# Moving the filler products, head norms and weight roundings within the attention units of a hybrid decoder kernel

**Trace summary.** How to read it: one execution, slowest core, us unless ns; L and a number is a source line. 1 busy time by engine, 2 the same in 40 slices (tenths; PEclk the granted TensorE clock), 3 DMA queues, 4 the chain that set the end, 5 groups by cost and what they waited for, 6 DMA issues and landing times.

```text
span 3219.3 us, 50875 instructions
## 1 busy us (share of the span) xinstructions
PE 3117.2 (97%) x19459; PEld 2847.0 (88%) x19459; DVE 1854.2 (58%) x4369; ACT 1027.8 (32%) x2117; POOL 901.3 (28%) x2061
## 2 busy tenths in 40 slices
PE   7999999899999999999999999998999999999999
PEld 7887777599999999999987777766999999999998
DVE  5676465655555555557467755647555555555663
ACT  4444344533111111115344433455321111111251
POOL 3111122505322324223322210333232333223231
PEclk8999999999999999999999999999999999999999
DMA  5211234512111111110221111336111121111111
GB/s 172 55 47 49 56 83 120 177 51 66 40 53 40 40 66 40 53 40 21 94 69 47 47 50 48 109 106 195 53 40 40 40 66 40 53 40 40 40 37 71
DMA packets 228570, 208.87 MB, mean 65 GB/s; under 512 B 36676, under 2 KB 207620, under 8 KB 226736
## 3 DMA queue, kind: packets, MB, share of 16 engines
q1 hardware_dynamic: 228328, 205.62, 21.1%
HBM read 173.96 MB, written 31.61 MB: 64 GB/s over the span
## 4 chain that ended last, share of the span: by engine, by line
PE 87%; DVE 8%; ACT 2%; issue 1%; POOL 1%; DMA 1%; SPq 0%; DVEq 0%; ACTq 0%
PE ps L923 25%; PE ps L925 24%; PE ps L924 24%; PE ps L1095 2%; PE ps L1066 2%; PE ps L1081 2%; POOL wlo L868 1%; PE ps L1038 1%; PE ps L1216 1%; PE ps L1290 1%; DVE lo L1943 1%; DVE att L2112 1%; DVE att L2101 1%; PE ps L1199 0%; PE ps L1031 0%
## 5 line engine op out<-in xcount | busy, mean ns | idle before, releaser
L868 POOL TENSOR_TENSOR wlo<-raw,whi 128x128 fp32r<-128x128 f32 (+3 forms) x1952 | 857.1, 478 | 1833.4 <-ACT whi L1483 1404.9
L923 PE MATMUL ps<-hi,wlo 128*128 128x344 f32 x2880 | 927.8, 322 | 10.0 <-POOL wlo L868 8.1
L925 PE MATMUL ps<-hi,whi 128*128 128x344 f32 x2880 | 922.3, 320 | 0.0
L924 PE MATMUL ps<-lo,whi 128*128 128x344 f32 x2880 | 921.6, 320 | 0.0
L923 PEld LDWEIGHTS ps<-hi,wlo 128*128 128x128 f32 x2880 | 544.4, 189 | 13.6 <-POOL wlo L868 8.6
L925 PEld LDWEIGHTS ps<-hi,whi 128*128 128x128 f32 x2880 | 543.5, 189 | 0.0
L924 PEld LDWEIGHTS ps<-lo,whi 128*128 128x128 f32 x2880 | 542.9, 188 | 0.6
L923 PE MATMUL ps<-whi,lo 128*128 128x512 f32 (+3 forms) x1056 | 413.4, 391 | 4.8 <-POOL wlo L868 4.3
L925 PE MATMUL ps<-whi,hi 128*128 128x512 f32 (+3 forms) x1056 | 390.3, 370 | 0.0
L924 PE MATMUL ps<-wlo,hi 128*128 128x512 f32 (+3 forms) x1056 | 388.7, 368 | 0.0
L2530 DVE TENSOR_TENSOR X<-X,ps 128x344 f32<-128x344 f32 x528 | 268.0, 511 | 184.7 <-PE ps L925 182.9
(11 more groups left out here) (325 smaller groups left out, 3873.6 us busy)
## 6 DMA issues: line engine op xcount, KB each, us to landing
raw<-in_w_up SPq DMA_DIRECT2D x44, 1024.0 KB, 5.1
raw<-in_w_in SPq DMA_DIRECT2D x112, 256.0 KB, 4.4
raw<-in_w_down SPq DMA_DIRECT2D x22, 1024.0 KB, 4.9
kvb<-in_cache_win_k SPq DMA_DIRECT2D x48, 256.0 KB, 3.3
cache<-in_cache_win_v SPq DMA_DIRECT2D x42, 256.0 KB, 3.7
X<-x_scratch SPq DMA_DIRECT2D x4, 2064.0 KB, 11.1
raw<-in_w_out SPq DMA_DIRECT2D x8, 1024.0 KB, 8.5
raw<-in_w_ple_gate SPq DMA_DIRECT2D x8, 1024.0 KB, 5.2
```

Source lines behind the costliest of these rows:

```text
L868: pool.tensor_tensor(out=wlo[:, s, r], in0=raw[:, s, r], in1=whi[:, s, r].bitcast(F32), op=ALU.subtract).then_inc(w_split, 1)
L923: nc.tensor.matmul(out, a_lo, b_hi, start=first, stop=False)
L924: nc.tensor.matmul(out, a_hi, b_lo, start=False, stop=False)
L925: return nc.tensor.matmul(out, a_hi, b_hi, start=False, stop=last)
```

**Timings so far.**

| what | value |
|---|---|
| median of 3 runs | 3222.94 us (3221.92 to 3225.03) |
| span of the profiled execution | 3219.3 us |
| own time of the profiled execution | not given apart from the three runs above |
| TensorE busy | 3117.2 us (97%) |
| VectorE busy | 1854.2 us (58%) |
| ScalarE busy | 1027.8 us (32%) |
| GpSimd busy | 901.3 us (28%) |

**Computes.**

```python
qa = partial_rope(rmsnorm(qa.reshape(B, T, H_A, HEAD_DIM), q_norm), pos)
ka = partial_rope(rmsnorm(ka.reshape(B, T, H_A, HEAD_DIM), k_norm), pos)
va = va.reshape(B, T, H_A, HEAD_DIM)
o_a = combine_by_denominators([dilated_band_stats(qa, ka, va, w, d)
                               for (w, d) in ((128, 1), (512, 4), (2048, 16))])
...
xp = merge_heads(xp, o_a, h_b, og, out_norm_a[i], out_norm_b[i], w_out[i])   # then ConvGLU and per-layer embedding
```

**Change tried.** The list of products per unit changes from 8, 8, 8, then 4 in eleven units and 2, 2 to 8, 8, 8, 6, 6, 6, 6, 5, 5, 4, 2, 2, 2, 2, 1, 1; both add up to 72. The norm steps of a pair's own last third go from units 1 to 3 to units 0 to 2 (pair 0 keeps its place); those of the next pair from 4 to 6 and 9 to 11 to 3 to 5 and 7 to 9 (in pair 0: 4 to 6 and 7 to 9). The turnings go from units 6, 7 and 8, 9 to 4, 5 and 6, 7 (pair 0 keeps its own); those in 12, 13 stay. The four half-block roundings go from units 3, 4, 5 and 7 to 8, 9, 10 and 11, and a sum of squares of the pair before from unit 7 to unit 6.

```diff
@@ -141,7 +141,7 @@
 
 
-FILL = (8, 8, 8, 4, 4, 4, 4, 4, 4, 4, 4, 4, 4, 4, 2, 2)
+FILL = (8, 8, 8, 6, 6, 6, 6, 5, 5, 4, 2, 2, 2, 2, 1, 1)
 
 THIN = tuple(p for p in range(1, 2 * PAIRS) if p != PAIRS)
@@ -156,10 +156,11 @@
 
     if p == 0 and u == 0:
         return 0, 1, 2
-    if 1 <= u < 4:
-        return p, 2, u - 1
+    late = 1 if p == 0 else 0
+    if late <= u < 3 + late:
+        return p, 2, u - late
     if p + 1 < PAIRS:
-        for x, a in enumerate((4, 9)):
+        for x, a in enumerate((3 + late, 7)):
             if a <= u < a + 3:
                 return p + 1, x, u - a
     return None
@@ -169,10 +170,11 @@
 
     if p == 0 and u in (2, 3):
         return 0, 1, u - 2
-    if u in (6, 7):
-        return p, 2, u - 6
+    first = 6 if p == 0 else 4
+    if u in (first, first + 1):
+        return p, 2, u - first
     if p + 1 < PAIRS:
-        for x, a in enumerate((8, 12)):
+        for x, a in enumerate((first + 2, 12)):
             if u in (a, a + 1):
                 return p + 1, x, u - a
     return None
@@ -217,7 +219,7 @@
     return i if (p, t) == (PAIRS + 1, 0) else i - 1
 
-ROUND = {3: (0, 0), 4: (0, 1), 5: (1, 0), 7: (1, 1)}
+ROUND = {8: (0, 0), 9: (0, 1), 10: (1, 0), 11: (1, 1)}
 
 def y_bank(t):
@@ -2149,7 +2151,7 @@
                         part = norm_part(p, u)
                         if part:
                             (norm_squares, norm_scale, norm_rope)[part[2]](part[0], part[1])
-                        if p and u == 7:
+                        if p and u == 6:
                             y_squares(p - 1, rowr[:, :], slice(4, NT))
                         elif p == 0 and u == 12:
                             dve.wait_ge(*at(gz_ln, 1))
```

**Forecast.** The prediction took TensorE to bound the attention stage, busy 174.55 of 185.00 us in layer 0. Its sum was -14 us of waits won + 4 us of new waits = -10 us, to 3213.5 us, range 3205 to 3223.

**After the run.** New time over old: 1.0108, so slower.

The changed kernel takes 3257.31 us (median of 4 runs, 3252.73 to 3260.40), the kernel before in the same comparison 3223.47 us. The ratio is 1.0108, with a 95% interval of 1.0096 to 1.0121: slower by about 34 us, where 3213.5 us was forecast. The profiled execution took 3257.01 us, with a span of 3255.2 us against 3219.3.

What follows compares the result with a forecast made beforehand.

Steps and rivals of the forecast that it cites:

- Where there was something to win: Attention stage: TensorE idle 10.45 us between 82 and 267 us of layer 0, about 12 us in layer 1.
- What the change would win: 14 us: Attention stage, both layers: 14 of some 22 us of TensorE waits on turnings, row maxima and yb would go.
- the first norm "still" end one unit ahead of its turning: First head norm in the attention stage: still ends one unit ahead of its turning, so some waiting stays; no size given.
- the 1.7 us wait of unit 12: Turning of queries and keys before an unnamed event, up to 1.7 us at once: should go with the second norm earlier.
- It gives the units with norm steps five or six products in place of four: Units with head-norm steps: added products give TensorE about 0.5 to 1.0 us more work each, while VectorE is full.
- The late units: 4 us of new waits: Units 10 to 15 lose one or two products each, some 0.4 to 1.0 us; new waits estimated at 4 us.
- The roundings "come later", with time enough: Weight roundings moved later: about 12 us left for the split of the last block, claimed to be enough.
- The way to slower that was named: Thinned late units leave mask, exp, turning bare: 0.45 us in 48 units, 22 us against 14 won, 3231 us; slower 0.12.

**Why the prediction was wrong.**

The forecast was a gain of 10 us to 3213.5 us; the kernel took 3257.3 us, 34 us more than before. **The main cause:** the products that fill TensorE's units come eight to a token tile, and a tile is added up in one PSUM bank. In the new list of products a tile ends inside a unit, with the next tile in the same bank, twice per pair (product 40 in unit 5, 56 in unit 8), and the product that opens the next tile must wait until ScalarE has emptied the bank. Those waits are 24.2 us where they were 0.4, and four of them come with a fall of TensorE's clock. With a list in which every tile ends with a unit, and units 11 to 15 as thin, the kernel took 3225.1 us.

- **Where there was something to win.** The forecast put TensorE's idle time in the attention stage at 10.45 us for most of layer 0 and some 12 us for layer 1, and named turnings and scores. That reading held: the whole stage had 12.3 and 12.6 us.
- **What the change would win: 14 us.** About right. The turnings' waits without a named event fell from 10.3 to 5.5 us over both layers and those on yb from 5.9 to 1.5 us, and the scores' waits in the units with norm steps went, all 7.2 us: 16 us together. One reading in it was wrong. The forecast had the first norm "still" end one unit ahead of its turning; in pairs 1 and 2 it had ended two units ahead (units 4 to 6, turned in 8), and the change made it one (3 to 5, turned in 6). So the 1.7 us wait of unit 12 went, but one of 1.4 us came in unit 6.
- **The step that failed: "It gives the units with norm steps five or six products in place of four".** The forecast treated products as filler that can be cut anywhere, and its sum has no term for the emptying of their bank: a cost put at nothing without a reason. The last five tiles of a pair share one bank, and the old list (8, 8, 8, 4, 4 ...) kept every tile's end at a unit's end. With one product moved across such an end the kernel was 19 us slower (into unit 8) and 13 us slower (into unit 9) than with whole tiles.
- **What was not looked at: the order on ScalarE.** The root of the second head norm, which waits for VectorE's squares, stands directly ahead of the emptying of the tile that product 55 ends. The change did not bring this order in: the kernel before had it too, but its product 56 came only 1.8 us after the emptying, so nothing waited. With that tile's end inside unit 8 the wait became 2.3 to 2.5 us. With the root put behind the emptying alone, the kernel took 3242.6 us, 15 us less, and those waits were 0.82 us. By the Trainium skill, PSUM — Partial Sum Buffer, section "Engine vs sequencer instructions", ScalarE's queue is strictly first in, first out. The trace agrees: the emptying was ready at 198 us and ran at 199.66, directly behind the root.
- **The clock.** Not in the forecast. Four of the six long waits were followed by a stretch at the lower level, where five transposes took 1.27 us in place of 0.71. The same unit took 8.1 to 8.5 us with such a stretch and 6.9 us without, from one exponential to the next, so the four are about 5.6 us (an estimate, 4 x 1.4).
- **The late units: 4 us of new waits.** The term that was mis-sized. All 10.0 us of the scores' waits now stand in unit 11, behind the thinned unit 10 (six of 1.58 to 1.72 us); the products with the values wait 2.8 us for ScalarE's copy and the turnings of the output 5.9 us for VectorE's in place of 1.6: about 17 us. With unit 10 at 4 products and units 11 to 15 as thin as in the change, the scores' waits there were 0.53 to 0.68 us. By these waits thinness was a second, smaller cause; no run changed unit 10 alone. The kernel with whole tiles won nothing over the one before (3.6 us slower by the medians, interval 0.00 to 0.19%): its waits for ScalarE's copy and for the outputs came to 6.3 and 6.0 us, and its TensorE rows count 3.6 us more as busy per layer.
- **The roundings "come later", with time enough.** The deadline held: no product of the attention stage waited for a low part. But their place was not free. With the roundings back in units 3, 4, 5 and 7 the kernel took 3270.5 us, as one then stood between root and emptying. With the old list and second norm as before but the rest of the change it took 3239.1 us; there GpSimd's work fell on VectorE's second norm, whose wide steps took 1.11 and 1.15 us in place of 0.95, and the first norm still ended one unit ahead of its turning.
- **The way to slower that was named**, 0.45 us in each of 48 late units and 3231 us, was not the one that came. Most of the loss sat at products 40 and 56, in units 5 and 8.

The two stages grew by 18.6 and 18.5 us, 37 us together (the whole span by 36). Of these, 23 us are TensorE's idle time: 16 us less at the old places, some 16 more from the late units and 23 more at the emptying. The other 14 us are in rows counted as busy. The kernel with whole tiles shows 7.2 us of them as well, without crossings and without a fall of the clock. They belong to the list and not to the crossings; a part of them is that nine more matrix instructions fall into each stretch, and the rest was not broken down. The 7 us that remain hold the 5.6 us of the clock.

**What to carry to other kernels.**

Before filler work is spread differently, mark the places where the next piece of it needs a buffer that another engine must empty, and keep those at points where other work follows: here one product of 0.5 us on the wrong side of such a point cost 13 to 19 us over eight pairs. Then read the emptying engine's queue in program order: a small step that waits for a third engine, standing ahead of the emptying, did no harm while other work covered both, and turned a 0.8 us wait into 2.45 us when nothing did. And when several moves are made at once, time them apart: the late roundings saved 13 us with the new list, while with the old list and the old second norm they fell on that norm, and that kernel was 18 us slower than the one before.

**What the runs showed of the hardware.**

In the attention stages of all these kernels, TensorE's clock fell to its lower level, for 3.4 us or twice that, only around its longest waits: around none of the 28 waits of 1.58 to 1.79 us, around six of the ten of 1.94 to 2.46 us, and around all twelve of 2.65 to 3.40 us. So a wait of about two microseconds can cost more than itself, and does not in every instance.

VectorE's wide products took 1.11 and 1.15 us in place of 0.95 while GpSimd subtracted, two rotary products 0.89 in place of 0.63, and the small steps 0.25 to 0.32 in place of 0.17 us. The Trainium skill, SBUF — State Buffer, section "SBUF: two separate sides", says that a VectorE instruction with two SBUF inputs and a GpSimd instruction that reads SBUF share a port pair as an exclusive lock and that the loser blocks. The trace agrees that they disturb each other; it shows a stretch of about a fifth on the wide steps.
